# Two more 2 MB places for weights in scratch, used by the first two experts of each layer

## The diff under test

The scratch is laid out anew: `slotA` holds `xs` and RC, 2 MB together, and `slotB` is the first 2 MB of a tile that holds RA, RB and RD; the small tiles that the experts use move into the last part of RD. Experts 0 and 1 are taken out of the loop. They use ring places for pieces 0 to 3, `slotB` for piece 4 and `slotA` for piece 5, once in each layer. The other 30 experts run in 10 turns of three through the ring. In addition one adaLN piece (`IN_B`) goes to `slotB` in layer 0. The loads of `slotB` wait for the end of the mixer, those of `slotA` for the last `open_sums`. The gather of group 1 now comes during expert 1, where it came during expert 2, and the padding matmuls ahead of the loops go from (0, 1) to (18, 17).

```diff
-TURNS = -(-NE // UNROLL)
-LAST_U = NE % UNROLL
+PEEL = 2
+TURNS = (NE - PEEL) // UNROLL
+RING_PEEL = 4
+AHEAD = NS - RING_PEEL
 GRP = UNROLL * BLK
 GCUT = 512 // GRP
-LOOP_PAD = (0, 1)
+LOOP_PAD = (18, 17)
...
+IN_B = ("ada", 1, 5, 0)
...
         at[piece] = n
-        n += 3 * NE if piece[0] == "experts" else 1
+        if piece != IN_B:
+            n += 3 * NE - 2 if piece[0] == "experts" else 1
...
-        xs = sb("xs", [P, NT, D])
+        slotA = sb("slotA", [P, SLOT])
+        xs = slotA[:, 0:NT * D].rearrange("p (t d) -> p t d", t=NT)
+        RC = slotA[:, NT * D:SLOT]
...
-        RA = sb("RA", [P, 2560])
-        RB = sb("RB", [P, 2560])
-        RC = sb("RC", [P, 2048])
-        RD = sb("RD", [P, 3072])
+        R = sb("R", [P, 8192])
+        RA = R[:, 0:2560]
+        RB = R[:, 2560:5120]
+        RD = R[:, 5120:8192]
+        slotB = R[:, 0:SLOT]
...
+                if piece == IN_B:
+                    sp.wait_ge(pt_done, 2)
+                    sp.dma_start(slotB, ada_w[l, a]).then_inc(b_full, 16)
+                elif kind == "ada":
                     load(n, None, 0, ada_w[l, a], SLOT, 1)
                 elif kind == "in" and w == 512:
                     load(n, None, 0, in_w[in_row[(l, a)]], SLOT, 1)
...
                 elif kind == "out":
                     load(n, None, 0, out_w[l, a], SLOT, 1)
                 else:
-                    def load_expert(turn, u, e):
-                        for j in range(2):
-                            load(n + 3 * u + j, turn, 1, moe_gu[l, bass.ds(e, 1), j].rearrange("a p n -> (a p) n"), SLOT, 1)
-                        src = moe_w_down[l, bass.ds(e, 1)].rearrange("a (p k) n -> p (a k) n", k=FC)
-                        load(n + 3 * u + 2, turn, 1, src, D, FC)
-
-                    with sp.Fori(0, NE // UNROLL) as turn:
-                        for u in range(UNROLL):
-                            load_expert(turn, u, turn * UNROLL + u)
-                    for u in range(NE % UNROLL):
-                        load_expert(NE // UNROLL, u, NE - NE % UNROLL + u)
+                    def source(e, j):
+                        if j < 2:
+                            return moe_gu[l, bass.ds(e, 1), j].rearrange("a p n -> (a p) n"), SLOT, 1
+                        return moe_w_down[l, bass.ds(e, 1)].rearrange("a (p k) n -> p (a k) n", k=FC), D, FC
+
+                    def load_turn(turn, e, pieces):
+                        for i in pieces:
+                            load(n + RING_PEEL + i, turn, 1, *source(e + i // 3, i % 3))
+
+                    for j in range(3):
+                        load(n + j, 0, 1, *source(0, j))
+                    load(n + 3, 0, 1, *source(1, 0))
+                    load_turn(0, PEEL, range(AHEAD))
+                    sp.wait_ge(x_ready, NT * (l + 1))
+                    if l == 0:
+                        sp.wait_ge(b_used, 1)
+                    sp.dma_start(slotB, source(1, 1)[0]).then_inc(b_full, 16)
+                    sp.wait_ge(x_opened, l + 1)
+                    sp.dma_start(slotA[:, :].rearrange("p (k n) -> p k n", k=FC), source(1, 2)[0]).then_inc(a_full, 16)
+                    load_turn(0, PEEL, range(AHEAD, 3 * UNROLL))
+                    with sp.Fori(1, TURNS) as turn:
+                        load_turn(turn, turn * UNROLL + PEEL, range(3 * UNROLL))
...
             def landed(piece):
+                if piece == IN_B:
+                    pe.wait_ge(b_full, 16)
+                    return slotB.rearrange("p (k n) -> p k n", k=KC), b_used
...
                 if l:
-                    open_sums((0, 1))
+                    open_sums((0, 1)).then_inc(x_opened, 1)
                     pad_program(l)
...
+                def ring_slot(i):
+                    return ring[(n0 + i) % NS][:, :]
...
+                def expert(e, tokens, slots, landed_expert, used, ready, gathers=None):
                     x0 = pe.value_load(tab[0:1, bass.ds(e, 1)], min_val=0, max_val=EXTRA)
                     x1 = pe.value_load(tab[0:1, bass.ds(e + 1, 1)], min_val=0, max_val=EXTRA)
-                    slots = [ring[(n0 + 3 * u + j) % NS][:, :] for j in range(3)]
-                    w = [s.rearrange("p (w k n) -> p w k n", w=2, k=KC // 2) for s in slots[:2]]
+                    w = [sl.rearrange("p (w k n) -> p w k n", w=2, k=KC // 2) for sl in slots[:2]]
                     w.append(slots[2].rearrange("p (k n) -> p k n", k=FC))
-
-                    def landed_expert(j):
-
-                        n = n0 + 3 * u + j
-                        pe.wait_ge(slot_full[n % NS], 16 * (n // NS + 1) + 16 * turn)
-
-
                     with pe.If(x0 < x1):
                         with pe.Fori(x0, x1) as x:
-                            if u == 0:
-                                pe.wait_ge(group_ready[l], 2 * turn + 2)
+                            if ready is not None:
...
+                def first_expert(j):
+                    pe.wait_ge(slot_full[(n0 + j) % NS], 16 * ((n0 + j) // NS + 1))
+
+                def second_expert(j):
+                    if j == 0:
+                        first_expert(3)
+                    elif j == 1:
+                        pe.wait_ge(b_full, 16 * (l + 2))
+                    else:
+                        pe.wait_ge(a_full, 16 * (l + 1))
+
+                def gather_both(g):
+                    gather_group(g, 0, 4)
+                    gather_group(g, 1, 7)
+
+                def loop_expert(turn, u):
+                    at_u = RING_PEEL + 3 * u
+
+                    def landed_expert(j):
+                        n = n0 + at_u + j
+                        pe.wait_ge(slot_full[n % NS], 16 * (n // NS + 1) + 16 * turn)
+
+                    def gathers():
+                        with pe.If(turn < TURNS - 1):
+                            gather_both(turn + 2)
+
+                    expert(turn * UNROLL + (PEEL + u), XG[:, :, BLK * u:BLK * u + BLK], [ring_slot(at_u + j) for j in range(3)], landed_expert,
+                           [slot_used[(n0 + at_u + j) % NS] for j in range(3)], 2 * turn + 4 if u == 0 else None,
+                           gathers if u == UNROLL - 1 else None)
+
+                expert(0, XG[:, :, 0:BLK], [ring_slot(j) for j in range(3)], first_expert, [slot_used[(n0 + j) % NS] for j in range(3)], 2)
+                expert(1, XG[:, :, BLK:2 * BLK], [ring_slot(3), slotB, slotA[:, :]], second_expert, [slot_used[(n0 + 3) % NS], None, None], None,
+                       lambda: gather_both(1))
                 with pe.Fori(0, TURNS) as turn:
-                    for u in range(LAST_U):
-                        expert(turn, u)
-                    with pe.If(turn < TURNS - 1):
-                        for u in range(LAST_U, UNROLL):
-                            expert(turn, u)
+                    for u in range(UNROLL):
+                        loop_expert(turn, u)
...
-                def select_group(g):
+                def select_group(g, width=GRP):
 
                     v.tensor_tensor(SELGQ, mid(iota_grp, 4), bc(PG, GRP), ALU.is_equal).then_inc(group_step[l], 1)
                     dve.wait_ge(group_step[l], 2 * g + 1)
                     v.tensor_tensor(SELG, SELGQ[:, 0:2, :], SELGQ[:, 2:4, :], ALU.add).then_inc(group_sel[l], 1)
-                    v.tensor_scalar(PG, PG, -float(GRP), None, ALU.add).then_inc(group_step[l], 1)
-
-                select_group(0)
+                    v.tensor_scalar(PG, PG, -float(width), None, ALU.add).then_inc(group_step[l], 1)
+
+                select_group(0, PEEL * BLK)
```

More of the change, by code:

```diff
@@ L176, in decoder_kernel @@
         slot_used = [sem(f"slot_used{i}") for i in range(NS)]
+        a_full = sem("a_full")
+        b_full = sem("b_full")
+        b_used = sem("b_used")
+        x_opened = sem("x_opened")
         x_in = sem("x_in")
@@ L322, in decoder_kernel @@
         otmp = RD[:, 2560:3072]
-        gv = RA[:, 0:D]
-        g2b = RD[:, 1536:1792]
+        gv = RD[:, 0:D]
+        g2b = RD[:, 1360:1616]
         sqx = RD[:, 2048:3072]
@@ L345, in decoder_kernel @@
         hss = small[:, 204:220].rearrange("p (t n) -> p t n", t=NT)
[L348 to L356, removed]
+        SEL = RD[:, 752:816].rearrange("p (t s) -> p t s", t=NT)
+        SELQ = RD[:, 816:944].rearrange("p (c s) -> p c s", c=4)
+        HP = RD[:, 944:1072]
+        SIL = RD[:, 1072:1200]
+        XS = RD[:, 2768:3024]
+        XT = RD[:, 1872:2128].rearrange("p (k s) -> p k s", k=KC)
+        HID = RD[:, 2128:2256].rearrange("p (f s) -> p f s", f=FC)
+        SC = RD[:, 2256:2512]
+        SCT = RD[:, 2512:2768]
         XG = hTb[:, 0:KC * GRP].rearrange("p (k s) -> p k s", k=KC)
@@ L359, in decoder_kernel @@
         SELGQ = hTb[:, (KC + NT) * GRP:(KC + NT + 4) * GRP].rearrange("p (c s) -> p c s", c=4)
[L360 to L363, removed]
+        Y = RD[:, 1616:1872]
+        posrow = RB[:, 1536:2048].rearrange("p (c t) -> p c t", c=2)
+        wrow = RB[:, 2048:2560].rearrange("p (c t) -> p c t", c=2)
```

(70 more changed lines are left out.)

## The computation

```
for l in range(DEPTH):
    sh1, sc1, g1, sh2, sc2, g2 = split(c_act @ ada_w[l] + ada_b[l], 6)
    h = rms_norm(x, norm_mix[l]) * (1 + sc1) + sh1
    x = x + g1 * (hybrid_mixer if l % 2 == 0 else mlstm_mixer)(h, ...)
    h = rms_norm(x, norm_ffn[l]) * (1 + sc2) + sh2
    x = x + g2 * hier_moe(h, ...)
...
def run(xb, e):                # a block of 32 tokens, expert e
    return (silu(xb @ w_gate[e]) * (xb @ w_up[e])) @ w_down[e]
```

## The kernel as it stood

| | |
|---|---|
| median of three runs | 1292.51 us |
| the profiled execution: its own time, its span | 1292.76 us, 1290.9 us |
| TensorE busy | 991.1 us, 77% |
| read from HBM | 488.73 MB, 379 GB/s over the span |
| chain that ended last | DMA 51%, TensorE 39%, VectorE 5%, issue 3% |
| expert loads (`in_moe_gu`, `in_moe_w_down`) | 192 of 2 MB |
| from issue to landing, median | 39.8 us and 38.5 us |
| L874 MATMUL (gate and up), idle before it | 192.4 us, of which 165.9 us for `in_moe_gu` |

### Profiler output for the unedited kernel

One profiled execution on the slowest core, in us unless ns is written; L12 is line 12 of the kernel. 1 busy time (PEld: TensorE's weight loads), 2 busy tenths in 40 slices (PEclk: granted clock), 3 DMA queues, 4 the chain that ended last, 5 costly groups with the idle time before them and its releaser, 6 DMA issues.

```text
span 1290.9 us, 25981 instructions
## 1 busy us (share of the span) xinstructions
PE 991.1 (77%) x10450; PEld 581.6 (45%) x10451; DVE 380.9 (30%) x1079; ACT 231.5 (18%) x555; POOL 5.7 (0%) x14
## 2 busy tenths in 40 slices
PE   4999998696785757767679999899966657666575
PEld 1477444463453424433456454556544334333342
DVE  0167543232222111122227652533311121111212
ACT  1121332111121101111131232323111011101110
POOL 1000000000000000000000000000000000000000
PEclk9899999898999888888979999699988798878988
DMA  9994959999999999999998954079999999999997
GB/s 388 427 383 156 429 216 374 427 428 428 429 427 428 430 429 428 428 430 429 428 426 354 373 213 175 21 297 373 431 429 428 428 430 428 428 429 430 428 427 306
DMA packets 35256, 490.29 MB, mean 380 GB/s; under 512 B 4149, under 2 KB 4333, under 8 KB 5525
## 3 DMA queue, kind: packets, MB, share of 16 engines
q1 hardware_dynamic: 34528, 487.98, 89.9%
q0 software_dynamic: 512, 1.76, 0.4%
q10 hardware_dynamic: 180, 0.05, 0.0%
HBM read 488.73 MB, written 1.06 MB: 379 GB/s over the span
## 4 chain that ended last, share of the span: by engine, by line
DMA 51%; PE 39%; DVE 5%; issue 3%; ACT 2%; SPq 0%; ACTq 0%; DVEq 0%
DMA ring<-in_moe_w_down 34%; DMA ring<-in_moe_gu 16%; PE bank L874 8%; PE bank L898 5%; PE bankacc L606 5%; PE bankacc L640 3%; PE bank L578 3%; PE bank L606 3%; DMA ring<-in_ada_w 2%; PE bank L842 1%; PE bankacc L503 1%; PE bankacc L866 1%; PE bank L640 1%; PE bankacc L578 1%; PE bankacc L814 1%
## 5 line engine op out<-in xcount | busy, mean ns | idle before, releaser
L874 PE MATMUL bank<-ring,hTb 128*32 128x256 f32 x4096 | 301.1, 447 | 192.4 <-DMA ring<-in_moe_gu 165.9
L874 PEld LDWEIGHTS bank<-ring,hTb 128*32 128x32 f32 x4096 | 140.1, 124 | 322.2 <-DMA ring<-in_moe_gu 195.7
L898 PE MATMUL bank<-ring,RA 128*32 128x256 f32 x2272 | 143.4, 394 | 40.5 <-DMA ring<-in_moe_w_down 38.1
L1641 DVE TENSOR_TENSOR RA<-RA,bank 128x128 f32<-128x128 f32 x71 | 27.1, 382 | 407.5 <-ACT RA L1207 407.5
L1207 ACT ACTIVATE RA<-bank 128x128 f32<-128x128 f32 x71 | 19.7, 278 | 649.6 <-PE bank L874 649.4
L898 PEld LDWEIGHTS bank<-ring,RA 128*32 128x32 f32 x2272 | 71.6, 112 | 99.0 <-DMA ring<-in_moe_w_down 51.0
L1647 DVE TENSOR_TENSOR RB<-bank,RD 128x256 f32<-128x256 f32 x71 | 30.1, 424 | 272.7 <-PE bank L898 272.7
L866 PE MATMUL bankacc<-RB,RA 32*128 32x256 f32 x1168 | 90.5, 426 | 3.7 <-DVE RA L1651 3.7
L842 PE MATMUL bank<-hTb,hbuf 128*128 128x96 f32 x704 | 84.6, 279 | 1.3 <-DVE hTb L1606 1.3
L842 PEld LDWEIGHTS bank<-hTb,hbuf 128*128 128x128 f32 x704 | 81.0, 193 | 8.9 <-issue 6.7
L1053 ACT ACTIVATE hTb<-bank,modc 128x96 f32<-128x96 f32 (+1 forms) x200 | 68.2, 445 | 88.5 <-PE bank L842 78.7
(11 more groups left out here) (312 smaller groups left out, 746.9 us busy)
## 6 DMA issues: line engine op xcount, KB each, us to landing
ring<-in_moe_gu SPq DMA_DIRECT2D x128, 2048.0 KB, 39.8
ring<-in_moe_w_down SPq DMA_DIRECT2D x64, 2048.0 KB, 38.5
ring<-in_ada_w SPq DMA_DIRECT2D x24, 2048.0 KB, 20.2
ring<-in_in_w SPq DMA_DIRECT2D x11, 2048.0 KB, 34.0
ring<-in_out_w SPq DMA_DIRECT2D x4, 2048.0 KB, 10.8
xs<-in_x SPq DMA_DIRECT2D x2, 512.0 KB, 4.4
RD<-mrow_hbm POOLq DMA_DIRECT2D x1, 1024.0 KB, 4.9
out_x<-xs SPq DMA_DIRECT2D x2, 512.0 KB, 3.3
```

Of the source, the lines that this page charges most:

```text
L874: last = mm(bank[5][32 * j:32 * j + 32, 0:2 * P], tokens[:, KC // 2 * i + k, :], w[i][:, :, k, P * j:P * j + P], start=(i + k == 0), stop= ...
L898: last = mm(bank[6][32 * j:32 * j + 32, 0:256], HID[:, f, :], w[2][:, f, 256 * j:256 * j + 256], start=(f == 0), stop=(f == FC - 1))
```

## Forecast, written ahead of the run

In steady state the weight stream (428 GB/s, 4.9 us per 2 MB piece) bounds both expert stages, with TensorE's releases limiting the early loads. Sum: 1292.5 - 1 + 1 = 1292 us, range 1286 to 1298.

## Timing with the edit

About level: a run takes 0.40% more time than it did.

The changed kernel takes 1296.90 us (median of 20 runs, 1291.92 to 1299.46), the kernel before 1290.39 us (20 runs, 1288.87 to 1292.83): ratio 1.0040, 95% interval 1.0033 to 1.0048. It is slower by 6.5 us, or 0.4%. The profiled executions are 1297.87 us (span 1296.1) and 1292.76 us (span 1290.9), 5.2 us apart in span.

A forecast was written before the change was run, and what follows sets the result against it.

The forecast's parts named there:

- The naive gain of two pieces: Layer 1's stream stands still ahead of the experts, places full; two more places would save two pieces, 9.8 us; prediction rejected this.
- The gain is 0 to 1 us in layer 0 and about 0 in layer 1: Expert stages: value of two extra places; layer 0 up to 4 us if TensorE is quicker, layer 1 loses it waiting.
- Stops for code: TensorE's first pass through an expert's code: up to 4.08 us for issue, five experts new where three were.
- The moved gather: Layer 0: 3.81 us gather, moved ahead of piece 7's release, takes nearly all of the at most 4.1 us gain.
- a stop ahead of expert 3: Layer 1: one 4 us stop delays piece 18; with 1 us padding about 1297.5 us, strongest way to slower, chance 0.27.
- A better placement of the code: TensorE's code: removes the stops and the lag binding both layers, giving 1284 us; the way to faster, chance 0.30.
- The padding matmuls: On TensorE's path: 1 us, counted with the 4 us stop in the way to about 1297.5 us, slower.
- The base of the sum: Whole kernel: starting time of 1292.5 us, from which 1 us was taken and to which 1 us was added.

## Review

### Why the prediction was wrong

The prediction forecast no change, 1292 us within 1286 to 1298, with 27% for slower. The measured 1296.90 us lies inside the range, but against the 1290.39 us of the kernel before it is 6.5 us slower, clear of noise. Below, a piece is one of the 2 MB loads of an expert stage, numbered from 0, three to an expert, so that pieces 6 to 8 are those of expert 2.

The main cause of the measured outcome is that experts 0 and 1 were taken out of the engine loop. With them outside the loop but all their weights in the ring, so with no extra place used, the kernel took 1300.74 us, 10.2 us more than before. The two places, with the one adaLN piece in them, give back 3.8 us. Taking experts out does two things: TensorE runs through more code for the first time, and one gather moves ahead of expert 2. That first passes through code are enough for a loss of this size is shown by the kernel before with only the first turn of TensorE's loop outside, and the padding matmuls that this needs: 1298.31 us, 8.0 us more, with weights, places and gathers untouched. That kernel runs six experts through new code where the changed one runs five. In the profiled executions the changed kernel is 5.2 us later than the kernel before, and 4.9 us of it are lost inside the two expert stages.

Point by point:

- *The naive gain of two pieces, 9.8 us in layer 1, does not come, because from piece 15 on a load waits for the same earlier expert as before.* Right in kind. In the changed kernel the stream ran without a stop into layer 0's experts, then moved 193 and 85 GB/s from 245 to 255 us, until expert 2 released its place. In layer 1 it fell to 5 GB/s at 875 to 880 us, until piece 15 was issued at 882.40 us.
- *The gain is 0 to 1 us in layer 0 and about 0 in layer 1.* Too small as a value of the places: 3.8 us, measured against the same code without them. In layer 0 the prediction held TensorE's first releases to their old times. Without the places the first load of the stage that has to wait, piece 9, is issued at 222.94 us where it was at 219.54, and from 220 to 225 us the stream moves 67 GB/s; with the places it moves 408. In the profiled executions the stage of layer 0 lost 4.2 us without the places and 2.2 us with them, and that of layer 1 lost 2.3 and 2.7 us, so inside the stages they are worth 2.0 us in layer 0 and nothing in layer 1. The rest of the 3.8 us is not located.
- *Stops for code: about 1 us in the sum.* This is the step that failed. The prediction named the stops, counted five experts against three, took the longest stop as 4.08 us, and put only 1 us into its sum for all that stood against the change. Measured in layer 0: stops of 4.03, 5.91, 2.02, 5.86 and 6.68 us, 24.5 us in all where the kernel before stopped for 11.8 us, and after three of them gate and up matmuls of 5.68 to 6.42 us in place of 3.66 us at half the granted clock. Three of these stops, 4.2 us longer than what stood there before, come ahead of the issue of piece 15. With the gather of 3.8 us and 2.6 us lost before the stage they issue it 10.9 us later, while the distance from its issue to the end of the stream had been about 7.5 us, an estimate from six pieces of 4.9 us after 219.54 us.
- *The moved gather takes what the places gain in layer 0.* Counted there, but not in layer 1, where it is the best reading of the loss: the stream ran dry before any stop of more than 0.74 us, with piece 15 issued 3.3 us later into the stage than before. The gather was not moved by itself in any run, so its share is argued from the traces.
- *In layer 1 a stop ahead of expert 3 delays piece 18.* Wrong expert and wrong piece. Experts 0 to 3 of layer 1 run their extra blocks, so code follows in sequence and they stop under 1 us (piece 18 at 897.40 us against 895.76). The long stop, 6.17 us, stands ahead of expert 4, the first that jumps over its extra block, and the stream still moved 410 to 423 GB/s from 905 to 920 us. It had run dry earlier, ahead of piece 15.
- *A better placement of the code could remove the stops and make it 1284 us.* Not borne out. The placement can move a stop: with TensorE's loop cut in two and (41, 14) padding matmuls the stop of 2.50 us in expert 0 was gone and layer 0's stage took 2.2 us less than before, but experts 1 and 2 still stopped for 5.10 and 5.21 us and the kernel took 1295.91 us. What the padding decides first is whether the loop stays loaded: with (0, 1) in place of (18, 17) the changed kernel took 1431.13 us, as the loop of layer 0 was then fetched again in every turn.
- *The padding matmuls cost 1 us on TensorE's path in layer 1.* Right in size for the matmuls themselves: 34 records in 1.05 us.
- The base of the sum, 1292.51 us from three runs, was 2.1 us above the median of twenty.

The shares of the 10.2 us are not all told apart. The profiled execution of the kernel with the two experts outside and no extra place is 8.1 us late at its last scatter: 1.7 us by the last `open_sums` of layer 0, 4.2 and 2.3 us in the two expert stages, and nothing net between them. The kernel with only the first turn outside is 6.5 us late: 2.7 us by the same point, 2.8 and 3.6 us in the stages, and 2.6 us regained between them. The changed kernel regains 2.3 us there as well. In both of these the granted clock was higher ahead of the experts of layer 1, 0.84 and 0.88 from 820 to 825 us, against 0.50 in the kernel before and in the one that regains nothing; so it takes no extra place to regain this. The padding was not run by itself. Its matmuls stand outside the expert stages and take no time there; but it moves the code, and how much that alone changes the stops is open.

### What to carry to other kernels

A place for weights that is used once per stage moves only the start of the stream. Ask which release issues the first load after the extra places are full, and hold its time against the end of the stream, with TensorE's own delays by the change included. Taking turns out of an engine loop is not free. In the changed kernel each expert of layer 0 whose code was new cost a stop of 2 to 7 us, the longer ones were followed by a stretch at the lower clock, and the first of them fell at the start of the stage, where the ring has no lead. Ask also what else moves with the experts, such as a gather. With a long engine loop, look at the packets of the instruction queue inside it: none is what is wanted (none from 300 to 590 us in the kernel before and in the changed one), and a shift by a few dozen instructions decided it here.

### What the runs showed of the hardware

- An engine loop of three experts on TensorE is either fetched once or fetched in every turn, by where it stands. With 18 and 17 padding matmuls 34 packets came on the instruction queue and the kernel took 1296.9 us; with 0 and 1, 114 packets and 1431.1 us. By the Trainium skill, "Runtime: NRT & Kernel Launch", section "Instruction fetch mechanics", TensorE's instruction memory is 128 KiB in blocks of 16 KiB, eight blocks. An estimate, with that page's 256 instructions to a block: by the timeline three experts with their extra blocks and one gather are 764 matmuls with a weight load each, 1528 instructions or 5.97 blocks before waits and branches are counted, so the loop is a little over six blocks long and touches seven or eight by its place. No run shows that this is the boundary.
- The code stops of 4 us and more in the changed kernel, 4.03 to 6.68 us, stood while the weight stream ran, and after them TensorE worked at a granted clock of about 0.50, 1.2 GHz (0.50 from 220 to 225 us). The stop of 2.02 us stood where the stream moved 193 GB/s, and the 64 matmuls after it took 3.66 us. In the middle of layer 0's stage, with loads issued some 40 us before they land, such a stop took 0.35 us of the stream in 50 us, in one execution.
- At the program's start, the kernels with 18 or more padding matmuls got their third or fourth adaLN piece about 1.2 us later (29.7 to 29.9 us against 28.6 to 28.8 us for the fourth), in all four traces, and those with none in none of four. Why is not known.
